# Memory attention as one stage with the projection of its values: queries' norm in the exponential's scale, softmax by head instead of by tile

**Trace summary.** The page is one execution under the profiler, slowest core; times in us unless marked ns, Lnnn a source line. Parts: engine busy times, 40 slices in busy tenths (PEclk is TensorE's granted clock), DMA queues, the critical chain, the costliest instruction groups (busy, mean ns, idle before and its releaser), DMA issues. The chain is left out here.

```text
span 2713.8 us, 34008 instructions
## 1 busy us (share of the span) xinstructions
PE 2603.3 (96%) x12132; PEld 2123.3 (78%) x12132; DVE 1429.3 (53%) x2139; ACT 945.1 (35%) x1660; POOL 373.1 (14%) x313
## 2 busy tenths in 40 slices
PE   6988999999999999999998898999999998999999
PEld 5866888877777788888877786788878777788887
DVE  5896444435687544443453565544434656544422
ACT  5454323223466332322334433332222224332321
POOL 2003000011165400012100130200011050300000
PEclk9999999999999999999998998999999998999999
DMA  4201333233200133323321031333223322133322
GB/s 148 78 1 57 99 98 94 72 107 129 82 1 1 57 99 96 96 72 108 107 81 32 23 103 46 91 95 97 83 85 119 93 85 93 57 98 94 96 97 70
DMA packets 61149, 219.82 MB, mean 81 GB/s; under 512 B 7152, under 2 KB 7408, under 8 KB 60672
## 3 DMA queue, kind: packets, MB, share of 16 engines
q1 hardware_dynamic: 58896, 209.15, 25.0%
q0 software_dynamic: 2160, 9.44, 1.0%
HBM read 216.47 MB, written 2.10 MB: 81 GB/s over the span
## 5 line engine op out<-in xcount | busy, mean ns | idle before, releaser
L212 PE MATMUL psum<-xh,wh 128*128 128x512 f32 x1880 | 738.2, 393 | 29.9 <-DVE wl L195 22.8
L214 PE MATMUL psum<-xh,wl 128*128 128x512 f32 x1880 | 734.7, 391 | 0.0
L213 PE MATMUL psum<-xl,wh 128*128 128x512 f32 x1880 | 734.6, 391 | 0.0
L189 ACT ACTIVATE wh<-raw 128x1024 fp32r<-128x1024 f32 x404 | 420.9, 1055 | 784.9 <-PE psum L214 777.2
L195 DVE TENSOR_TENSOR wl<-raw,wh 128x1024 fp32r<-128x1024 f32 x404 | 551.4, 1377 | 130.0 <-ACT wh L189 127.1
L212 PEld LDWEIGHTS psum<-xh,wh 128*128 128x128 f32 x1880 | 354.3, 188 | 106.3 <-issue 24.1
L214 PEld LDWEIGHTS psum<-xh,wl 128*128 128x128 f32 x1880 | 354.0, 188 | 75.2
L213 PEld LDWEIGHTS psum<-xl,wh 128*128 128x128 f32 x1880 | 354.3, 188 | 74.1
L212 PE MATMUL psum<-hidden_high,wh 128*128 128x512 f32 x704 | 276.4, 393 | 4.2 <-DVE wl L195 3.7
L213 PE MATMUL psum<-hidden_low,wh 128*128 128x512 f32 x704 | 274.1, 389 | 0.0
L214 PE MATMUL psum<-hidden_high,wl 128*128 128x512 f32 x704 | 274.0, 389 | 0.0
(11 more groups left out here) (382 smaller groups left out, 3289.0 us busy)
## 6 DMA issues: line engine op xcount, KB each, us to landing
raw<-ffn_in SPq DMA_DIRECT2D x176, 512.0 KB, 3.5
raw<-ffn_out SPq DMA_DIRECT2D x64, 448.0 KB, 4.2
raw<-ffn_out SPq DMA_DIRECT2D x32, 512.0 KB, 3.6
raw<-pw SPq DMA_DIRECT2D x24, 512.0 KB, 3.6
raw<-o_w_hgg SPq DMA_DIRECT2D x12, 512.0 KB, 4.1
raw<-w_q SPq DMA_DIRECT2D x8, 512.0 KB, 3.5
raw<-w_o SPq DMA_DIRECT2D x8, 512.0 KB, 3.5
raw<-e_w_qk SPq DMA_DIRECT2D x8, 512.0 KB, 3.6
```

The costliest lines, as they stand in the source:

```text
L189: self.nc.scalar.activation(self.wh[:, slot, :], self.raw[:, slot, :], ACT.Copy).then_inc(self.weights_high.sem, 1)
L212: nc.tensor.matmul(out, ah, bh, start=start, stop=False)
L213: nc.tensor.matmul(out, ah, bl, start=False, stop=False)
L214: return nc.tensor.matmul(out, al, bh, start=False, stop=stop)
```

**Starting point.**

| what | value |
|---|---|
| time, median of 3 runs | 2710.07 us (2708.39 to 2711.19) |
| profiled execution: own time / span | 2715.63 us / 2713.8 us |
| PE busy | 2603.3 us, 96% of the span |
| DVE busy / ACT busy | 1429.3 us (53%) / 945.1 us (35%) |
| granted TensorE clock, mean | 0.981 |
| maximum of one tile, DVE L2835 (128x256) | 420 ns |
| division of one tile, DVE L2845 (128x256) | 354 ns |
| copy of one tile's transposes, ACT L2820 (128x256) | 380 ns |
| scaling of one query head, DVE L1226 (128x512) | 747 ns |

**Computes.**

```python
def memory_cross_attention(h, m, w_q, w_kv, w_o, g_qn, g_kn):
    B, S, _ = h.shape
    M = m.shape[1]
    q = rms_norm((h @ w_q).reshape(B, S, XA_HEADS, XA_HEAD_DIM), g_qn)
    kv = m @ w_kv
    k = rms_norm(kv[..., :XA_WIDTH].reshape(B, M, XA_HEADS, XA_HEAD_DIM), g_kn)
    v = kv[..., XA_WIDTH:].reshape(B, M, XA_HEADS, XA_HEAD_DIM)
    logits = jnp.einsum('bshd,bmhd->bhsm', q, k).astype(jnp.float32) / np.sqrt(XA_HEAD_DIM)
    p = jax.nn.softmax(logits, axis=-1).astype(v.dtype)
    o = jnp.einsum('bhsm,bmhd->bshd', p, v).reshape(B, S, XA_WIDTH)
    return o @ w_o
```

**Patch.** The stages for squares, values, sums, scaling and attention become one stage. The sums over squares stand between the eight steps of the values' projection. The keys alone are spread and scaled, by the product of both gains; the queries' inverse norm is kept by token and given to the exponential as its scale. Maximum, bias and reciprocal are taken once for a head (four tiles), and the transposes of a head are copied in one instruction.

```diff
-        add(HeadSquares(qsum))
-        add(HeadSquares(ksum))
-        add(ProjectTokens(c, f"xa_wv{layer}", mem.parts, mem, mv, tiles_=2))
-        add(qsum)
-        add(ksum)
-        add(HeadScale(c, ksum, [c.col("xa_gk", layer)] * XAH))
-        hn = add(HeadScale(c, qsum, [c.col("xa_gq", layer)] * XAH))
-        att = add(MemoryAttention(c, layer, q, mk, mv, parts, normed))
+        att = add(MemoryAttention(c, layer, mem, qs, keys, mv, parts))
...
     def tensor(self, pe):
+        after(pe, c.banks_freed, self.product0 - 2)
+        for k in range(KD):
+            self.step(pe, k)
+            if k < 2:
+                for h in (2 * k, 2 * k + 1):
+                    self.query_sums(pe, h)
+            elif k < 4:
+                for h in (2 * k - 4, 2 * k - 3):
+                    self.key_sums(pe, h)
+            elif k == 5:
+                self.spread_keys(pe)
+            elif k == 6:
+                pe.wait_ge(c.banks_freed.sem, self.product0)
+                self.score(pe, 0)
+                self.score(pe, 1)
+        for h in range(XAH):
+            if h + 2 < XAH:
+                self.score(pe, h + 2)
+            self.turn(pe, h)
+            if h >= 1:
+                self.weigh(pe, h - 1)
+        self.weigh(pe, XAH - 1)
...
+    def exp(self, act, h):
+        self.wait(act, self.biased, h + 1)
+        if h >= 2:
+            self.wait(act, self.turned, h - 1)
+        for i in range(NT):
+            ins = act.activation(self.probs[h % 2][:, i, :], self.score_tile(h, i), ACT.Exp,
+                                 bias=self.stats(1, h)[:, i:i + 1], scale=self.stats(4, h)[:, i:i + 1],
+                                 accum_out=self.stats(2, h)[:, i:i + 1])
+        ins.then_inc(self.exped.sem, 1)
...
     def vector(self, dve):
...
+        c.ahead(c.split_low, dve, self.panel0, 2, 0, 4)
+        self.maximum(dve, 0)
+        self.maximum(dve, 1)
+        self.share(dve, 0)
+        dve.wait_ge(c.panels_used.sem, self.panel0 + 4)
+        for a in range(2):
+            dve.tensor_copy(self.values[:, a, :], c.psum[:, a, :]).then_inc(self.kept.sem, 1)
+        self.maximum(dve, 2)
+        self.share(dve, 1)
+        self.maximum(dve, 3)
+        self.share(dve, 2)
+        self.share(dve, 3)
```

More of the change, by code:

```diff
@@ L2756, with __init__ @@
     SCALE = 1.0 / float(np.sqrt(P))
-    def __init__(self, c, layer, q, keys, values, parts, wait):
-        self.c, self.q, self.keys, self.values, self.parts, self.held_until = c, q, keys, values, parts, wait
+    SCORE_BANKS, TURN_BANK, OUT_BANK, SPREAD_BANK, STAT_BANK = (2, 6), 4, 0, 4, 7
+    def __init__(self, c, layer, mem, queries, keys, values, parts):
+        self.c, self.mem, self.queries, self.keys, self.values, self.parts = c, mem, queries, keys, values, parts
+        self.layer, self.q, self.k = layer, queries.dest, keys.dest
+        self.weights = f"xa_wv{layer}"
+        self.panel0, self.product0 = c.take_panels(4), c.take_products(RING_BANKS)
+        assert self.product0 % RING_BANKS == 0
@@ L2760, in __init__ @@
         n = f"xa{layer}_"
-        self.probs = [c.arena(n + f"p{k}", 56 + k, [P, MEM]) for k in range(3)]
+        self.probs = [c.arena(n + f"p{k}", 56 + 4 * k, [P, NT, MEM]) for k in range(2)]
         self.pt = [c.arena(n + f"pt{k}", 24 + 4 * k, [P, 2, S]) for k in range(2)]
[L2763 to L2771, removed]
-    def tensor(self, pe):
[L2774 to L2801, removed]
@@ L2803, in scalar @@
-    def scalar(self, act):
[L2804 to L2827, removed]
@@ L2829, in vector @@
-    def vector(self, dve):
[L2830 to L2849, removed]
+        self.r = c.place(n + "rms", [P, XAH * NT + 2 * XAH])
@@ new lines, in __init__ @@
+        self.gain = c.place(n + "gain", [P, 1])
+        self.q_rows = [c.pre[:, 0, :], c.pre[:, 1, :], c.up[:, 0, :], c.up[:, 1, :]]
+        self.k_rows = [c.square[:, h // 2, h % 2 * MEM:(h % 2 + 1) * MEM] for h in range(XAH)]
+        names = ("xm_square", "xm_stat", "xm_root", "xm_inverse", "xm_spread", "xm_keys", "xm_values", "xm_scores",
+                 "xm_max", "xm_bias", "xm_exp", "xm_sum", "xm_probs", "xm_turned", "xm_copied", "xm_out", "xm_high",
+                 "xm_ready")
+        (self.squared, self.stat, self.root, self.inverse, self.spread, self.scaled, self.kept, self.scores,
+         self.maxed, self.biased, self.exped, self.summed, self.probd, self.turned, self.copied, self.out, self.high,
+         self.ready) = [c.flag(x) for x in names]
@@ new lines, in __init__ @@
+        counts = ((self.squared, 2 * XAH), (self.stat, 1), (self.root, 1), (self.inverse, 3), (self.spread, 2),
+                  (self.scaled, XAH), (self.kept, 2), (self.scores, XAH), (self.maxed, XAH), (self.biased, XAH),
+                  (self.exped, XAH), (self.summed, XAH), (self.probd, XAH), (self.turned, XAH), (self.copied, XAH),
+                  (self.out, XAH), (self.high, XAH), (self.ready, XAH))
+        self.base = {s: s.reserve(k) for s, k in counts}
+        self.ready0 = self.base[self.ready]
@@ new lines, in wait, with score_tile, stats, sync @@
+    def wait(self, eng, signal, value):
+        eng.wait_ge(signal.sem, self.base[signal] + value)
+    def score_tile(self, h, i):
+        return self.c.psum[:, self.SCORE_BANKS[h % 2] + i // 2, i % 2 * MEM:(i % 2 + 1) * MEM]
+    def stats(self, k, h):
+        return self.c.small[:, 16 * k + 4 * h:16 * k + 4 * h + 4]
+    def sync(self, sp):
+        c, w = self.c, self.c.dram[self.weights]
+        for j in range(4):
+            n = self.panel0 + j
+            c.load_panel(sp, n, None, n, w[j], PANEL)
@@ new lines, in tensor @@
+    def tensor(self, pe):
+        c = self.c
+        after(pe, c.banks_freed, self.product0 - 2)
[20 more added lines that the diff above has]
+        self.weigh(pe, XAH - 1)
@@ new lines, in step @@
+    def step(self, pe, k):
+        c = self.c
+        ah, al = self.mem.parts
+        n = self.panel0 + k // 2
+        slot, w = n % SLOTS, slice(k % 2 * 512, k % 2 * 512 + 512)
+        if k % 2 == 0:
+            pe.wait_ge(c.weights_split.sem, n + 1)
+        for i in range(2):
+            t = slice(i * P, (i + 1) * P)
+            mm = three(c.nc, c.psum[:, i, :], ah[:, k, t], al[:, k, t], c.wh[:, slot, w], c.wl[:, slot, w], k == 0,
+                       k == KD - 1)
+        if k % 2 == 1:
+            mm.then_inc(c.panels_used.sem, 1)
@@ new lines, in query_sums, with key_sums @@
+    def query_sums(self, pe, h):
+        c = self.c
+        self.wait(pe, self.squared, h + 1)
+        for i in range(NT):
+            at = h * NT + i
+            pe.matmul(c.psum[:, self.STAT_BANK, at:at + 1], self.q_rows[h][:, i * P:(i + 1) * P],
+                      c.sq["mean128"][:, 0:1], start=True, stop=True, skip_group_check=True)
+    def key_sums(self, pe, h):
+        c = self.c
+        self.wait(pe, self.squared, XAH + h + 1)
+        for i in range(2):
+            at = XAH * NT + 2 * h + i
+            mm = pe.matmul(c.psum[:, self.STAT_BANK, at:at + 1], self.k_rows[h][:, i * P:(i + 1) * P],
+                           c.sq["mean128"][:, 0:1], start=True, stop=True, skip_group_check=True)
+        if h == XAH - 1:
+            mm.then_inc(self.stat.sem, 1)
@@ new lines, in spread_keys @@
+    def spread_keys(self, pe):
+        c = self.c
+        self.wait(pe, self.inverse, 2)
+        for h in range(XAH):
+            for i in range(2):
+                at = XAH * NT + 2 * h + i
+                mm = pe.matmul(c.psum[:, self.SPREAD_BANK + h // 2, (2 * (h % 2) + i) * P:(2 * (h % 2) + i + 1) * P],
+                               self.r[:, at:at + 1].to_broadcast([P, P]), c.sq["ident"][:], start=True, stop=True,
+                               skip_group_check=True)
+            if h % 2 == 1:
+                mm.then_inc(self.spread.sem, 1)
@@ new lines, in score, with turn @@
+    def score(self, pe, h):
+        self.wait(pe, self.scaled, h + 1)
+        if h >= 2:
+            self.wait(pe, self.exped, h - 1)
+        for i in range(NT):
+            mm = pe.matmul(self.score_tile(h, i), self.q[:, h, i * P:(i + 1) * P], self.k[:, h, :], start=True,
+                           stop=True, skip_group_check=True)
+        mm.then_inc(self.scores.sem, 1)
+    def turn(self, pe, h):
+        c = self.c
+        self.wait(pe, self.probd, h + 1)
+        if h >= 1:
+            self.wait(pe, self.copied, h)
+        for a in range(2):
+            for i in range(NT):
+                mm = pe.transpose(c.psum[:, self.TURN_BANK + a, i * P:(i + 1) * P],
+                                  self.probs[h % 2][:, i, a * P:(a + 1) * P], c.sq["ident"][:])
+        mm.then_inc(self.turned.sem, 1)
@@ new lines, in weigh @@
+    def weigh(self, pe, h):
+        c = self.c
+        self.wait(pe, self.kept, 2)
+        self.wait(pe, self.copied, h + 1)
+        if h >= 2:
+            self.wait(pe, self.ready, h - 1)
+        for a in range(2):
```

(120 more changed lines are left out.)

**Forecast.** TensorE was taken as the bound: 40 us of work plus 2 idle make 42 us a layer, 17 less, 34 in all; with 2 us a layer allowed for the clock, 30 stay, giving 2680 us, range 2669 to 2692.

**Effect.** The edit saved 1.4% of the run time.

| kernel | median, us | range of the runs, us |
|---|---|---|
| before | 2710.37 | 2708.39 to 2711.19 |
| changed | 2673.64 | 2669.76 to 2680.16 |

The ratio of the changed kernel to the one before is 0.9864, with a 95% interval of 0.9853 to 0.9875: 36.7 us less between the medians. The profiled execution of the changed kernel took 2669.76 us and is the shortest of its runs.

The account below looks back on a forecast made before the run.

Parts of the forecast that it names:

- The bound and the direction: Whole kernel: TensorE sets the end, so what the stretch from values' to output projection loses, the kernel loses; faster, chance 0.95.
- The projection, the sums and the spreading: TensorE's work ahead of the attention, per layer: 48 matmuls 10.9 us, 24 sums 5.3 us, spreading the keys 1.9 us.
- The transposes: TensorE in the attention: eight transposes a head at 0.22 us each.
- products: TensorE in the attention: one weighing of the values a head, 1.96 us each.
- The idle time: TensorE's waits after the change: some 2 us by head 1, making 42 us a layer with the 40 of work.
- its parts: Head 0, from score to transpose: maximum 1.2 us, four exponentials with reads 2.4 us, four divisions 1.4 us, 5.6 us given.
- The clock: TensorE's granted clock: passes between full steps should help, waits by head may lower it; 2 us a layer allowed.
- The way to the other side: Attention: heads run without overlap, some 12 us each, 67 us instead of 59 a layer, ending at 2726 us; slower 0.03.
- idle time by tile: Before the change, TensorE partly idle in this stretch, waiting for the softmax; claimed to go entirely.

**Why the prediction was right, and which of its terms were off.**

**The main cause** is the softmax by tile and the order it gave the engines, about 15 of the 36.7 us; 6 to 8 of these are the order alone. Before, TensorE issued the scores of a tile only one or two tiles ahead of their use. Each time it ran the product with the values (1.96 us), VectorE and ScalarE ran out of scores and stood idle; afterwards TensorE waited for them, because its transposes need their results (3.6 us in 7 waits in the first layer). In the kernel before, the timeline shows VectorE idle 1.94 us ahead of the maximum behind such a product:

```profile
1675.23 0.42 DVE L2835 TENSOR_REDUCE small<-psum 128x1 f32<-128x256 f32 x1 [1.94 <-PE psum L2781]
```

By head, two whole heads of scores are in PSUM before the product. With the softmax put back by tile in the changed kernel the time was 2688.7 us against 2673.6, 15.1 us of the 36.7; with that softmax by tile but its scores issued four tiles ahead it was 2679.2 us, so 9.6 of the 15.1 us come back from order and depth. Depth alone is not it: with four score banks and the old order the time was 2687.2 us, 8.0 us above the same banks with the scores ahead. What remains, 5.5 us, fits TensorE's own work, which two transposes at a time make longer: it was busy 21.2 us in that attention and 19.3 us in the changed one, first layer. That last step is read from the traces and was not isolated.

The clock is mixed into these medians. Three stretches from the keys' projection to the output projection were granted 1.00 over their whole length and can be compared without it (length, busy us by engine, granted clock, DMA share, GB/s): by tile with four score banks, second layer; the same with the scores ahead, first layer; and the changed kernel, first layer, 50.0 us with 47.84 busy.

```profile
2232.60:2289.80 57.20, 50.45 (x290) 38.58 (x288) 36.31 (x94) 31.60 (x71) 0.00 (x0) 1.00 0.32 102
...
1612.70:1666.70 54.00, 49.83 (x290) 39.06 (x288) 36.45 (x94) 31.68 (x71) 0.00 (x0) 1.00 0.35 108
```

At equal clock the order gave 3.2 us a layer, 2.6 of it idle time of TensorE, and the softmax by head 4.0 us more. The version by tile with two score banks was granted 0.95 in both layers and took 61.3 and 61.4 us. So a part of the 15.1 us is that the clock was lower with the softmax by tile; no run holds the clock fixed and varies the softmax alone.

**The other parts.** With only the queries' norm moved into the exponential, the kernel before fell by 5.8 us. With sums, spreading and first scores put back behind the projection, the changed kernel rose by 6.3 us. These three, 15.1, 5.8 and 6.3 us, leave 9.5 of the 36.7 us, which the runs show only as a remainder: the softmax by head and the merged stage together, put on top of the folded norm, gave 25.4 us (2705.4 to 2680.0), not 15.1. The stretches of the profiled executions give 21.1, 9.7 and 7.2 us for the same three and leave 2.4 of 40.4 us, so the size of the remainder depends on the measure. The traces name candidates, untested alone: one root chain in place of two, so that from the first sum to the first score 9.8 us passed with the merged stage and its sums behind the projection, in place of 11.3 with the folded norm alone; the table load of 1.28 us, which stood in the chain ahead of the first exponential and is now beside the projection; and TensorE starting the values' projection without the 0.5 us wait for the last keys.

**The bound and the direction.** The prediction said that TensorE sets the end and that what the stretch loses the kernel loses. This held: the stretches became 40.4 us shorter and the medians 36.7 us. It gave 2680 us, 30 us less; the measured 2673.64 us lies in its range of 2669 to 2692. It put the time from the values' projection to the output projection at 42 us a layer and allowed 2 for the clock; that time was 38.5 us in the first layer and 40.0 in the second.

**The projection, the sums and the spreading** were put at 10.9, 5.3 and 1.9 us. The sums took 1.95, 1.68, 0.79 and 0.79 us in the chain of the first layer, 5.2 together, and the spreading 1.78 us. Right.

**The transposes** were put at 0.22 us each, 7.0 us a layer. This was the mis-sized term. The rows that the price came from showed two transposes alone, 0.44 us, and that time does not grow in proportion to their number. In the changed kernel's chain:

```profile
1651.91 1.11 PE psum L2885 x8
...
1657.80 1.06 PE psum L2885 x8
1658.86 3.44 PE psum L2896 x8
```

Eight take 1.1 us, 0.14 each, so four heads come to some 4.3 us, 2.7 us a layer less than the sum had. The last row shows two products with the values in 3.44 us where the sum had 3.9, which is 1.0 us a layer less if all four go at that pace.

**The idle time** by head was followed and put at 2 us a layer. TensorE's waits in the attention were 1.8 us, 0.8, 0.5 and 0.5, and 0.3 stood ahead of the sums. Right, and so were its parts: maximum 1.22 us against 1.2, exponentials 2.3 us from first to last against 2.4, four divisions 1.14 us against 1.4.

**The clock** was allowed 2 us a layer. In the first layer it stayed at 1.00 through the whole stretch, so nothing was taken; in the second it was 0.91 in the first half, which took 19.0 us against 17.4. Of the 4 us allowed, 1.6 were used. That sums between full steps help held in the first layer: there the spreading took 1.78 us, and with the sums put together behind the projection the clock fell to 0.50 and it took 3.78. It did not hold throughout, since in the second layer the clock fell to 0.50 from 2237.4 to 2240.0 us with the sums between the steps. The Trainium skill, TensorE: Matmul & The Clock Gate, section "What's actually happening", has the two levels of 1.2 and 2.4 GHz and calls the lower one the default that activity lifts; by that rule alone one would look for idle time, and the trace does not agree with that in full, as TensorE's record was busy for 5.33 of the 5.40 us before the fall.

**The way to the other side**, one head after the other at 12 us each and 2726 us, did not come about: the attention, from the first score to the output projection, took 21.1 us for four heads, 5.3 us a head.

**What the prediction did not have**: why the kernel before lost its time. It named "idle time by tile" and summed what would be there after the change, which gives a good total without the cause: it has neither the idle time as long as the product nor the order behind it. The total is near because the new kernel's work was priced term by term, and the terms that were off, transposes, products and clock, were all put too high, so they added up and did not cancel. It also did not see that the exponential would cost more with its scale read per token: 475 ns became 567. The Trainium skill, ScalarE: Activation LUTs, section "What ACT_TABLE_LOAD costs", puts each such pointer operand at about 93 ns more; the trace agrees, with 92. At 16 exponentials a layer that is 1.5 us of ScalarE's time, and ScalarE had room in the changed kernel, with 15.3 us busy of 21.1; with the norm folded alone the attention grew by 1.3 us, at a clock of 0.88 in place of 0.94.

**What to carry to other kernels.**

When an engine alternates between a producer's short work and a long product, look at the other engines' idle time just behind the product: if it is as long as the product, issue more of the producer's work ahead of it, by a longer lag on that engine alone; here a head then took 5.3 us in place of 6.85. Lengthening all engines' lags alike adds buffers and no lead: a head took 6.86 us. Batching small instructions is a second matter: with the hand-offs unchanged it was worth 0.8 us of 2674. Price passes on TensorE from rows where they stand as many in a row as they will after the change.

**What the runs showed of the hardware that was not expected.**

The granted clock began to fall while passes of one column were still running: in the variant with the sums together, 5.40 us with 5.33 us of records ran at 0.97, their last 0.5 us at 0.70, and the next 3.9 us at 0.50, with no longer gap between them than the 0.7 us of root and reciprocal. The same passes between full steps of 512 columns ran at 1.00 in the first layer of the changed kernel. Its second layer, with the same instructions, was granted 0.91 in its first half, with 2.6 us at 0.50 in which TensorE was busy throughout; no run explains the difference.

Two transposes of 128x128 take 0.44 us and eight take 1.04 to 1.11 us. Four maxima of 256 elements in a row took 1.43 us and one of 1024 elements 1.22 us.
